# The second pool group with channels on partitions: shifted sums on GpSimd in place of band products on TensorE

## The edit

Group 1 (four tokens) is projected like group 0: channels on partitions, 512 tokens to a step ("pq4"), weights as the stationary operand. ACT copies the result to a row of t12_t in float32 with three earlier tokens ahead of it. POOL fills those three columns and adds the row, shifted by one, two and three tokens, in two additions into a float32 buffer. DVE makes of it the sum minus three times the token and writes bfloat16; at the start of the sequence three small steps correct the first 16 tokens. The four-token band products, their copies and the token-major projection of the group are gone. The factor 1/4 moves into the folded weights. The order of the pooling steps changes: group 0 first, then group 2's projection in turn with group 1, then group 3's projection in turn with group 2's bands, then group 3's bands.

```diff
--- before.py
+++ after.py
@@ -174,6 +174,8 @@
     def pool_units(self, b, hf, g):
         if g == 0:
             return [[("pq", b, hf, cc, tq), ("diff", b, hf, cc, tq)] for cc in range(2) for tq in range(2)], []
+        if g == 1:
+            return [[("pq4", b, hf, cc, tq), ("diff4", b, hf, cc, tq)] for cc in range(2) for tq in range(2)], []
         proj = [[("pp", b, hf, g, gi)] for gi in range(4)]
         band = [[("band", b, hf, g, cc, tq)] for cc in range(2) for tq in range(2)]
         return proj, band
@@ -222,7 +224,7 @@
         inv = [[[("rden", b, hp, q)] for q in range(4)] for hp in range(2)]
         mul = [[[("att", b, hp, q)] for q in range(4)] for hp in range(2)]
         mixed = self.pooled(pj, bd)
-        tail = [[f for u in mixed[a:z] for f in u] for a, z in ((0, 2), (2, 4), (4, 6), (6, 8), (8, 10), (10, 12))]
+        tail = [[f for u in mixed[a:z] for f in u] for a, z in ((0, 3), (3, 5), (5, 7), (7, 8), (8, 10), (10, 12))]
         for i in range(4):
             tail[2 + i].append(inv[0][i])
             if i < 3:
@@ -241,10 +243,8 @@
 
     def pooled(self, pj, bd):
 
-        out = [[p, d] for p, d in zip(pj[0], pj[1])]
-        for g in range(2, 4):
-            out += [[p, d] for p, d in zip(pj[g], bd[g - 1])]
-        return out
+        out = [[u] for u in pj[0]] + [[p, q] for p, q in zip(pj[2], pj[1])]
+        return out + [[p, d] for p, d in zip(pj[3], bd[2])]
 
     def attention(self, b, fills):
         values = {ph: self.v_units(b, ph // 2 + 1) for ph in (1, 3)}
@@ -469,6 +469,11 @@
                 self.up_by("h_act" if s[2] % 2 == 0 else "h_dve", s)
             elif k == "hcv":
                 self.up_by("h_dve", s)
+            elif k == "diff4":
+                self.up_by("shift", s, 3)
+                if s[2] == 0 and s[4] == 0:
+                    self.up_by("lead", s, 2)
+                self.up_by("diff", s)
             elif k in ("scale1", "diff", "ex", "att", "close", "feed", "square", "h2", "x1", "foldprep"):
                 self.up_by(k, s)
             elif k in ("rden", "pair", "keysum"):
@@ -514,7 +519,7 @@
                 self.taker[s] = "dve"
 
     def count_banks(self):
-        one = {"mod": 1, "qk": 1, "v": 1, "sc": 2, "pv": 1, "fold": 1, "pp": 1, "pq": 1, "band": 1, "gate": 3, "close": 1,
+        one = {"mod": 1, "qk": 1, "v": 1, "sc": 2, "pv": 1, "fold": 1, "pp": 1, "pq": 1, "pq4": 1, "band": 1, "gate": 3, "close": 1,
                "wo": 1, "down": 1, "up": 2}
         filled, taken, extra = [0] * 8, [0] * 8, [None] * 8
         held = [False] * 8
@@ -596,8 +601,8 @@
             return [("v", s[1], s[2])]
         if k == "pp":
             return [("pi", s[1], s[2], s[3])]
-        if k == "pq":
-            return [("pi", s[1], s[2], 0)]
+        if k in ("pq", "pq4"):
+            return [("pi", s[1], s[2], 1 if k == "pq4" else 0)]
         if k == "fold":
             return [("bp", s[1])]
         if k in ("gate", "close"):
@@ -772,6 +777,8 @@
         self.att_ready = f("att_ready")
         self.uh_ready = f("uh_ready")
         self.diff_ready = f("token_difference_ready")
+        self.shift_done = f("shifted_sum_done")
+        self.lead_done = f("leading_sum_done")
         self.pg_ready = f("pool_map_ready")
         self.merged_ready = f("merged_ready")
         self.fed = f("stat_fed")
@@ -815,6 +822,12 @@
 
     def hist(self, cc):
         return self.cT_t[:, 4 + cc, 0:1]
+
+    def hist4(self, cc):
+        return self.part(self.cT_t[:], 16, 1 + 3 * cc, [[1, 3]])
+
+    def row4(self, n, off, w):
+        return self.part(self.t12_t[:], 2048, 640 * (n % 3) + off, [[1, w]])
 
     def ps(self, bk, off, dims, p0=0, n=P):
         return self.part(self.psum[bk][:], 512, off, dims, p0, n)
@@ -1021,9 +1034,9 @@
                               [(m.hT[:, kk, tk:tk + 128], m.w(sl, kk, 0, 256)) for kk in range(KC)])
             ins.then_inc(m.full[t.bank], 1)
 
-        elif k == "pq":
+        elif k in ("pq", "pq4"):
             _, b, hf, cc, tq = s
-            sl = landed(("pi", b, hf, 0))
+            sl = landed(("pi", b, hf, 1 if k == "pq4" else 0))
             h_ready(b, 2 * hf + tq)
             t = opened((s, 0))
             t0 = hf * HALF + tq * 512
@@ -1072,7 +1085,8 @@
             sl = landed(("fo", b, hf, mo // 2))
             for cc in range(2):
                 pe.wait_ge(m.diff_ready, c.value["diff", ("diff", b, hf, cc, tt)])
-            for g in range(1, 4):
+                pe.wait_ge(m.diff_ready, c.value["diff", ("diff4", b, hf, cc, tt)])
+            for g in range(2, 4):
                 for cc in range(2):
                     in_sbuf((("band", b, hf, g, cc, tt), 0))
             t = opened((s, 0))
@@ -1278,6 +1292,15 @@
                 nc.scalar.copy(m.hist(cc), m.psum[t.bank][:, 511:512])
             nc.scalar.copy(m.sg(cc * 1024 + tq * 512, 512), m.psum[t.bank][:, :]).then_inc(m.taken[t.bank], 1)
 
+        elif k == "pq4":
+            _, b, hf, cc, tq = s
+            n = 2 * cc + tq
+            t = filled((s, 0))
+            if n == 3:
+                act.wait_ge(m.diff_ready, c.value["diff", ("diff4", b, hf, 0, 0)])
+                act.wait_ge(m.shift_done, c.value["shift", ("diff4", b, hf, 0, 1)])
+            nc.scalar.copy(m.row4(n, 3, 512), m.psum[t.bank][:, :]).then_inc(m.taken[t.bank], 1)
+
         elif k == "band" and c.taker[s] == "act":
             _, b, hf, g, cc, tq = s
             t = filled((s, 0))
@@ -1287,7 +1310,7 @@
         elif k == "gate":
             _, b, hf, mo, tt = s
             si = 2 * tt
-            act.wait_ge(m.diff_ready, c.value["diff", ("diff", b, hf, 1, 1)])
+            act.wait_ge(m.diff_ready, c.value["diff", ("diff4", b, hf, 1, 1)])
             if mo > 0:
                 t = c.bank[("gate", b, hf, mo - 1, tt), 2]
                 act.wait_ge(m.taken[t.bank], t.taken)
@@ -1511,6 +1534,27 @@
                 nc.vector.tensor_tensor(m.t2(o + 1, [[1, 511]]), m.sg(u, 511), m.sg(u + 1, 511),
                                         ALU.subtract).then_inc(m.diff_ready, 1)
 
+        elif k == "diff4":
+            _, b, hf, cc, tq = s
+            n = 2 * cc + tq
+            first = hf == 0 and tq == 0
+            in_sbuf((("pq4", b, hf, cc, tq), 0))
+            dve.wait_ge(m.shift_done, c.value["shift", s])
+            v, out = nc.vector, (2 + cc) * 1024 + tq * 512
+            c0 = 16 if first else 0
+            ins = v.scalar_tensor_tensor(m.t2(out + c0, [[1, 512 - c0]]), m.row4(n, 3 + c0, 512 - c0), -3.0,
+                                         m.ybs_f[:, n % 2, c0:512], ALU.mult, ALU.add)
+            if first:
+                dve.wait_ge(m.c1_landed, 64)
+                lead = m.ybs_f[:, n % 2, 0:16]
+                done = c.value["lead", s] - 2
+                v.tensor_tensor(lead, lead, m.row4(n, 3, 16), ALU.add).then_inc(m.lead_done, 1)
+                dve.wait_ge(m.lead_done, done + 1)
+                v.scalar_tensor_tensor(lead, lead, 4.0, m.corr_t[:, 1, :], ALU.mult, ALU.mult).then_inc(m.lead_done, 1)
+                dve.wait_ge(m.lead_done, done + 2)
+                ins = v.scalar_tensor_tensor(m.t2(out, [[1, 16]]), m.row4(n, 3, 16), -4.0, lead, ALU.mult, ALU.add)
+            ins.then_inc(m.diff_ready, 1)
+
         elif k == "foldprep":
             dve.wait_ge(m.pg_landed, 16)
             dve.wait_ge(m.c1_landed, 64)
@@ -1518,7 +1562,7 @@
                 for g in range(4):
                     ins = nc.vector.tensor_scalar(m.pool_map(ec, g, 0, 256), m.sg(ec * 1024 + g * 256, 256),
                                                   m.prm[:, 4, 2 * g + ec:2 * g + ec + 1],
-                                                  1.0 / POOL_W[g] if g == 0 else 1.0, ALU.mult, ALU.mult)
+                                                  1.0 / POOL_W[g] if g < 2 else 1.0, ALU.mult, ALU.mult)
             ins.then_inc(m.pg_ready, 1)
 
         elif k == "pp" and c.taker[s] == "dve":
@@ -1526,7 +1570,7 @@
             t = filled((s, 0))
             dve.wait_ge(m.fold_landed[g % 2], 32)
             for gg in (g - 2, g + 2):
-                if 1 <= gg < 4 and (hf == 1 or gg < g):
+                if 2 <= gg < 4 and (hf == 1 or gg < g):
                     dve.wait_ge(m.uh_ready, c.value["uh", ("pp", b, 0, gg, 3)])
             nc.vector.tensor_copy(m.u_t[:, g % 2, 1 + 2 * gi:3 + 2 * gi, :],
                                   m.psum[t.bank][:, :].rearrange("p (a c) -> p a c", c=256)).then_inc(m.taken[t.bank], 1)
@@ -1566,6 +1610,8 @@
             dve.wait_ge(m.taken[t.bank], t.taken)
             if mo > 0:
                 dve.wait_ge(m.merged_ready, c.value["close", ("close", b, hf, mo - 1, tt)])
+            else:
+                dve.wait_ge(m.diff_ready, c.value["diff", ("diff4", b, hf, 1, 1)])
             t = filled((s, 2))
             nc.vector.tensor_tensor(m.t12_t[:, 2 * tt, :], m.psum[t.bank][:, :], m.sg_t[:, 2 * tt, :],
                                     ALU.mult).then_inc(m.taken[t.bank], 1)
@@ -1679,6 +1725,30 @@
```

(24 more changed lines are left out.)

## The program it belongs to

```python
POOL_WINDOWS = (2, 4, 8, 16)

def causal_multiscale_pool(u):               # u: (B, S, G, C)
    B, S, G, C = u.shape
    uf = u.astype(jnp.float32)
    cs = jnp.cumsum(uf, axis=1)
    pos = jnp.arange(S)
    outs = []
    for g, w in enumerate(POOL_WINDOWS):
        csg = cs[:, :, g]
        lagged = jnp.pad(csg, ((0, 0), (w, 0), (0, 0)))[:, :S]
        count = jnp.minimum(pos + 1, w).astype(jnp.float32)[None, :, None]
        outs.append((csg - lagged) / count)
    return jnp.stack(outs, axis=2) - uf

# in reference():
u = pool_in.reshape(B, S, N_POOL_GROUPS, POOL_GROUP_WIDTH)
pm = causal_multiscale_pool(u).astype(x.dtype)
pg = jnp.einsum('bsgc,gce->bsge', pm, w_pool_group[l]).reshape(B, S, POOL_WIDTH) * pool_scale[l]
branch_b = pg @ w_branch_pool[l]
merged = jax.nn.sigmoid(ga) * branch_a + jax.nn.sigmoid(gb) * branch_b
```

## Where the time went without the edit

| | |
|---|---|
| time, median of 3 runs | 1935.37 us (1935.21 to 1937.78) |
| the profiled execution's own time | 1934.93 us |
| its span on the slowest core | 1933.9 us |
| busy PE / DVE / ACT / POOL | 1860.0 / 885.8 / 746.4 / 336.5 us |
| share of the span | 96% / 46% / 39% / 17% |
| chain that ended last, PE's share | 91% |
| granted TensorE clock of the eight cores | 0.997 to 0.998 |

### Profiler output for the unedited kernel

How to read it: one execution, slowest core, us unless ns; L and a number is a source line. 1 busy time by engine, 2 the same in 40 slices (tenths; PEclk the granted TensorE clock), 3 DMA queues, 4 the chain that set the end, 5 groups by cost and what they waited for, 6 DMA issues and landing times.

```text
span 1933.9 us, 32237 instructions; the slowest of 8 cores (1931.9 to 1933.9 us)
## 1 busy us (share of the span) xinstructions
PE 1860.0 (96%) x11084; PEld 956.4 (49%) x11268; DVE 885.8 (46%) x1450; ACT 746.4 (39%) x1295; POOL 336.5 (17%) x500
## 2 busy tenths in 40 slices
PE   1999999999999999999999999999999999999996
PEld 1666754444446444444455666444444554444444
DVE  1545653552325535524266656355232473552326
ACT  1656542641015326410257645256101452551026
POOL 1333000210014002100134300020000500201021
PEclk9999999999999999999999999999999999999998
DMA  9979653454344656556442123543443456448402
GB/s 192 222 117 159 107 132 66 77 88 76 66 88 92 163 106 120 94 114 155 85 110 67 24 48 96 118 78 66 76 88 65 78 138 167 77 71 145 80 1 88
DMA packets 60252, 193.41 MB, mean 100 GB/s; under 512 B 6976, under 2 KB 9024, under 8 KB 58816
## 3 DMA queue, kind: packets, MB, share of 16 engines
q0 software_dynamic: 38016, 136.20, 40.6%
q1 hardware_dynamic: 22080, 55.14, 9.0%
HBM read 300.24 MB, written 18.87 MB: 165 GB/s over the span
## 4 chain that ended last, share of the span: by engine, by line
PE 91%; issue 3%; DVE 2%; DMA 2%; ACT 1%; POOL 0%; DVEq 0%; ACTq 0%; POOLq 0%
PE ps L918 60%; PE ps L1164 15%; PE ps L941 8%; PE ps L1122 2%; PE ps L1108 1%; DMA wring<-w_qk 1%; PE ps L993 1%; PE ps L967 1%; PE ps L1133 1%; DVE T L1616 1%; DVE T L1623 1%; DMA wring<-w_ada 1%; PE ps L1044 1%; PE ps L998 1%; DVE T L1463 0%
## 5 line engine op out<-in xcount | busy, mean ns | idle before, releaser
L918 PE MATMUL ps<-T,wring 128*128 128x512 bf16 x3129 | 702.7, 379 | 4.3
L918 PEld LDWEIGHTS ps<-T,wring 128*128 128x128 bf16 x3200 | 311.7, 98 | 380.7 <-issue 5.4
L1164 PE MATMUL ps<-T,wring 128*128 128x512 bf16 (+1 forms) x1446 | 309.0, 370 | 2.7 <-ACT st_t L1330 0.9
L1374 ACT ACTIVATE sg_t<-ps 128x512 f32<-128x512 f32 x176 | 103.5, 596 | 530.8 <-PE ps L918 524.8
L1630 DVE TENSOR_TENSOR T<-ps,sg_t 128x512 bf16<-128x512 f32 x176 | 121.0, 691 | 408.4 <-PE ps L918 364.8
L1599 DVE SCALAR_TENSOR_TENSOR T<-ps,GA,T 128x512 f32<-128x512 f32 (+1 forms) x264 | 193.7, 734 | 194.3 <-PE ps L1164 147.3
L918 PE MATMUL ps<-hT,wring 128*128 128x512 bf16 x1128 | 258.9, 379 | 1.4 <-DVE u_t L1531 0.2
L1164 PEld LDWEIGHTS ps<-T,wring 128*128 128x128 bf16 x1472 | 142.7, 98 | 162.7 <-issue 5.3
L941 PE MATMUL ps<-hT,wring 128*128 128x512 bf16 x723 | 171.0, 384 | 8.8 <-DMA wring<-w_qk 4.1
L918 PE MATMUL ps<-wring,hT 128*128 128x256 bf16 x1536 | 178.7, 273 | 0.0
L918 PEld LDWEIGHTS ps<-hT,wring 128*128 128x128 bf16 x1152 | 111.9, 98 | 132.5
(11 more groups left out here) (134 smaller groups left out, 1566.9 us busy)
## 6 DMA issues: line engine op xcount, KB each, us to landing
wring<-w_gate POOLq DMA_DIRECT2D x40, 512.0 KB, 6.4
wring<-w_up POOLq DMA_DIRECT2D x40, 512.0 KB, 8.1
T<-xT SPq DMA_DIRECT2D x32, 512.0 KB, 11.9
wring<-w_down POOLq DMA_DIRECT2D x32, 512.0 KB, 8.1
T<-xT SPq DMA_DIRECT2D x14, 1024.0 KB, 13.6
outT<-T SPq DMA_DIRECT2D x56, 256.0 KB, 3.2
wring<-w_ada POOLq DMA_DIRECT2D x24, 512.0 KB, 11.0
wring<-w_pi POOLq DMA_DIRECT2D x16, 512.0 KB, 6.1
```

The lines of the kernel that those rows point to most:

```text
L918: ins = nc.tensor.matmul(out, lhsT, rhs, start=(i == 0), stop=(i == len(pairs) - 1))
L1164: ins = nc.tensor.matmul(m.psum[t.bank][:, 0:w], m.w(sl, kf, (mo % 2) * 128, 128), m.act(kf, c0, w), start=(kf == 0), stop=(kf == nf - 1))
L1374: nc.scalar.activation(m.sg_t[:, c.gate_place[s], :], m.psum[t.bank][:, :], AF.Silu).then_inc(m.taken[t.bank], 1)
```

## On the chip

Run time went up by 2.1%.

| | before | changed |
|---|---|---|
| time | 1935.37 us | 1975.71 and 1976.49 us |
| ratio to before, 95% interval | | 1.0208 (1.0191 to 1.0224) |
| span of the slowest core | 1933.9 us | 1974.7 us |
| granted TensorE clock of the cores, profiled execution | 0.997 to 0.998 | 0.989 to 0.991 |

The change made the kernel about 40 us slower. (Further runs, in which one die or both had a lower clock, are left out of these numbers.)

The account below looks back on a forecast made before the run. PE was taken to bound the kernel where the change acts. At most 6.4 us of band products saved, minus about 4.5 us, made about 2 us less: 1933.4 us, with 1929 us to about 1939.5 us as the alternatives.

Parts of the forecast that it names:

- POOL keeps up: Group 1's sums: POOL needs about 3 us for a step and gets one each 3.6 us.
- the eight PSUM banks cover DVE's wait: Second halves: the eight banks were expected to hide DVE's wait for ACT and POOL from PE.
- a fixed lag of 4 us: DVE's new step, waiting for ACT's copy and two POOL additions, runs about 4 us behind PE.
- its 1.6 us: Second halves: a half's share of the band saving, of which the whole 3.2 us there was to be kept.
- 2 to 3 us of new PE idle time in each: First halves: PE idles behind DVE's wait, 4 to 6 us in all, against 3.2 us won there.
- the gain of the bands: Sixteen band products of 0.40 us leave PE's stream, four in each of four halves: at most 6.4 us.
- the two kinds of projection cost PE the same: Group's projection: 1.91 us for sixteen narrow matmuls against 1.89 us for eight wide ones, so nothing is won.
- The strongest case against itself: First halves: DVE, held by POOL, starts the gates late, 5 us each, giving about 1939.5 us; no chance given.

## Looking back

### Why the prediction was wrong

**The main cause.** The kernel became 40 us slower (1976 against 1935.4 us) because DVE's step of the four-token sum stood in DVE's queue right behind its projection, and so DVE waited there for ACT's copy and POOL's additions, 60 us in all, with work behind it that PE and ACT needed. With that one step moved back by two pairs of PE steps, so that it stood behind a later projection of another group, and the copy and the additions left in place, the kernel took 1940.4 us: 36 of the 40 us were gone.

**The step that failed: that POOL keeps up, and that the eight PSUM banks cover DVE's wait.** The prediction compared POOL's work per sum, about 3 us, with the 3.6 us that PE takes from one projection of the group to the next, and took a fixed lag of 4 us that PSUM would hide. POOL's work was sized rightly (2.8 us a sum with its small copy), but the conclusion would hold only if the three engines worked like a pipeline. They did not. In a second half DVE's wait held up a norm step, ACT's next norm step waited for that, and the copy that POOL needs for the next sum stood behind it in ACT's queue. So each sum began only when the last was done: sums came 5.7 us apart in the later turns, not 3.5 us, PE ran out of work, and each second half lost 9.3 us where the prediction had it keep its 1.6 us. When those norm steps were moved out from between the four projections, a second half's stage fell from 44.6 to 38.0 us, with DVE's step where it was. And when one of POOL's additions was done twice, about 1 us more a sum, every stage grew by 4.2 to 5.0 us. A pipeline with room would not have moved.

**First halves: right kind, wrong size.** The prediction saw the wait there, with the attention results' evacuations behind it, and gave 2 to 3 us of new PE idle time in each. PE's idle time there was 7.7 and 8.9 us (0.4 us before), and the stages grew by 9.9 and 9.3 us. With DVE's step moved back alone they took 38.9 and 39.1 us, as before, so the place of that step is the cause here too. The way seems to be a like round, through the softmax: DVE's score additions stand behind the sum, ACT's exponentials wait for them, and the next copy stands behind those. The trace after shows one, ACT alone:

```profile
229.88 0.75 ACT L1236 ACTIVATE T<-T 128x256 bf16<-128x256 f32 x2 [6.29 <-DVE T L1486]
230.53 0.57 ACT L1302 COPY t_t<-ps 128x512 f32<-128x512 f32 x1
```

ACT waits 6.3 us for a score addition; the copy comes right behind. The sums of this half came 8.0, 3.1 and 9.6 us apart, so two of its three turns were slow. That this is the round in first halves is read from the trace; no run took it apart alone.

**Not priced: the clock.** The prediction counted idle time and nothing after it. In the four stages PE's idle time grew by 32.0 us (33.5 against 1.5 us), and its busy time by 5.7 us, though the bands were gone; together that is the stages' growth of 37.7 us. With DVE's step moved back the same matmuls kept PE busy 141.4 us, at full clock, against 152.5 us in the changed kernel: so some 11 us are what the lower clock level cost (an estimate, as the traces miss a few matmul records). Behind a 5.3 us gap sixteen of them took 3.58 us in place of 1.91 us, with the granted clock at 0.50, the lower of its two levels, 1.2 in place of 2.4 GHz. On core 2 another 5.1 us of growth lie outside the stages (42.8 less 37.7 us); they were not traced.

**Right, as far as the runs show: the gain of the bands.** With the step moved back and POOL's additions cut to 64 of 512 columns, so that the two engines hardly met, the four stages took 142.7 us against 148.3 us before, 5.6 us less, close to the 6.4 us counted; the kernel took 1931.3 us, 0.9978 of before (0.9967 to 0.9989). That run leaves the four-token mean out; it shows how far the time can come down. Some luck is in the 6.4 us: they are sixteen times one reading of 0.40 us, and its neighbours in the trace before (229.41 to 229.72 and 234.52 to 234.82 us, a band product to the next projection) give 0.31 and 0.30 us, which makes about 5 us. That the two kinds of projection cost PE the same was not measured by itself.

**Not seen: DVE and POOL slow each other.** With the step moved back and the additions whole, DVE no longer waited for POOL, but worked beside it, and the kernel stayed at 1940.4 us, 0.2% above before. DVE steps beside an addition took up to 1.76 us in place of 0.69 us; DVE was busy 8.0 us longer in the four stages than with the short additions (114.3 against 106.3 us), and the stages were 7.6 us longer (150.3 against 142.7 us). So in the stages even the better order does not bring the bands' gain home: it is spent on this. The kernel's whole difference, 9.1 us, is not this alone, as on some cores the clock fell in the one run and on none in the other.

The strongest case against itself that the prediction named, a DVE held by POOL that delays scores, attention products and gates, was the right mechanism for first halves, at 5 us each; it came in all four stages and at about twice that. Its sum is also half a microsecond off: two times 5 us less the 6.4 us of the bands is 1939.0 us, not 1939.5.

### What to carry to other kernels

When work moves to an idle engine, do not compare its busy time with the pace of the rest; follow one item through every queue it enters, and ask what stands behind each wait. If a later item's first step can stand behind an earlier item's last one on any engine, the round's whole latency is the pace. Place the step that collects a result some steps behind the one that starts it, and check that DVE and POOL do not then read SBUF side by side all through the stage.

### What the hardware showed that was not expected

In these runs a DVE step with two SBUF operands that met a POOL addition did not run slower all along, it stood still. With DVE's step placed later, one that began 0.17 us after the start of a 1.04 us addition ended 0.55 us after that addition's end, and took 1.42 us; the next met a second addition and took 1.75 us, while the addition took 1.53 us in place of 1.27 us. Eleven such steps of one core, begun 0.05 to 0.99 us into an addition, all ended 0.54 to 0.56 us after it, whenever they had begun. The Trainium skill says in "SBUF — State Buffer", section "SBUF: two separate sides", that the port pair which DVE and GpSimd share is "an exclusive lock, not a bandwidth split"; these durations agree. It can go the other way: once DVE's step took its usual 0.66 us, and the addition that had begun 0.06 us before it took 1.94 us in place of 1.27 us. DVE steps with an operand in PSUM, begun 0.26 and 0.33 us into an addition, took 0.70 and 0.68 us, as alone. In the changed kernel itself the standing still hardly shows (DVE's new steps took 0.67 to 0.69 us), because DVE was standing still for POOL anyway: the wait hid the contention.

The granted clock stayed full in the pooling stages before, with 1.5 us of PE idle time in 148 us, and fell to 0.50 behind idle times of 3.0 and 5.3 us in the changed kernel, which made each such wait dearer than its own length. It is not the same on every core: with DVE's step placed later, it fell behind a wait of 1.85 us on one core (0.53 from 248 to 250 us) and stayed at 1.00 behind one of 1.79 us on another.
